# Narrower second parts for expert items: 32 rows in column strips in place of up to 64 rows in split parts

### What does this kernel compute?

```python
D_MODEL = D_FF = SEQ = 1024; N_EXPERTS, TOP_K, LIMIT, ALPHA = 32, 4, 7.0, 1.702
# h: the residual stream after the mixer;  u2 = rms_norm(h, norm2_g), 1024 tokens x 1024, float32
logits = u @ router_w + router_b
top_vals, top_idx = lax.top_k(logits, TOP_K)       # 4096 (token, expert) pairs over 32 experts
gates = softmax(top_vals)
# for each expert e, over its own tokens:
gu = u[tok] @ w_gu[e] + b_gu[e]                    # 1024 x 2048 weights
gate, up = minimum(gu[:, :D_FF], LIMIT), clip(gu[:, D_FF:], -LIMIT, LIMIT)
act = (up + 1) * gate * sigmoid(ALPHA * gate)
h[tok] += gates * (act @ w_down[e] + b_down[e])    # 1024 x 1024 weights
return rms_norm(h, final_g)
```

### What does the change do?

A second block holds at most 32 rows (`SUB`); a rest of 33 rows and more is an item of its own. The second block isn't split: its 32 rows are kept as plain float32 (`x2T`), and each of its matmuls writes 32 of the 128 partitions of a bank, so that four column strips hold four quarters of a group's 512 columns, straight from `raw`. A `raw` buffer is loaded again only when these products are made too. The first block's products are the ones of an item without a second block. The columns and rows of the weights are laid out in another order on the host, so that rows are turned by reading them with a stride and a 32x32 block transpose on VectorE turns the second block. The second block's rows are gathered and added as four quarters of a row, one in each strip.

```diff
-HALF_ROWS = P // 2
-ROWS = P + HALF_ROWS
+SUB = P // 4
-            "past": np.broadcast_to(np.arange(1, MOST, dtype=f) * P + HALF_ROWS, (P, MOST - 1)),
+            "past": np.broadcast_to(np.arange(1, MOST, dtype=f) * P + SUB, (P, MOST - 1)),
-            dve.scalar_tensor_tensor(out=few, in0=b, scalar=float(P + HALF_ROWS), in1=a, op0=ALU.is_le, op1=ALU.mult).then_inc(items, 1)
+            dve.scalar_tensor_tensor(out=few, in0=b, scalar=float(P + SUB), in1=a, op0=ALU.is_le, op1=ALU.mult).then_inc(items, 1)
...
-            def chunk(i, e, ch):
+            def chunk(i, e, ch, both, before):
                 sp.wait_ge(*low_done(i, ch - RAW))
+                sp.wait_ge(sub_made.sem, sub_made.at(before, 0) + both * ((ch - RAW) // 2 + 1))
...
-                    last = pe.transpose(x_ps[:, n, :], xg[b][:, n * P:(n + 1) * P], k.c["ident"])
+                    last = pe.transpose(x_ps[:, n, :], by_tile[:, n, :], k.c["ident"])
...
-            def second_block(ch):
-            def by_weights(i, ch):
...
+            def sub_gate_up(i, g):
+                if g == 0:
+                    pe.wait_ge(x2_turned.sem, x2_turned.at(i, 1))
...
+                out = acc[g % 2][1]
+                for q in range(4):
+                    pe.matmul(out[strip(q), 0:P], sel_sub, bias_sub[:, g * 512 + q * P:g * 512 + (q + 1) * P], start=True, stop=False)
+                for n in range(KT):
+                    w = raw[(2 * g + n // 4) % RAW]
+                    for q in range(4):
+                        last = pe.matmul(out[strip(q), 0:P], x2T[:, n, :], w[:, n % 4, q * P:(q + 1) * P],
+                                         start=False, stop=n == KT - 1)
+                last.then_inc(sub_made.sem, 1)
+
+            def sub_down(i, half):
+                pe.wait_ge(sub_acts.sem, sub_acts.at(i, 20 if half else 13))
+                for s in range(2):
+                    w, out = raw[(8 + 2 * half + s) % RAW], y2_sums[s]
+                    for n in range(4 * half, 4 * half + 4):
+                        for q in range(4):
+                            last = pe.matmul(out[strip(q), 0:P], a2T[:, n, :], w[:, n % 4, q * P:(q + 1) * P],
+                                             start=n == 0, stop=n == KT - 1)
+                last.then_inc(sub_made.sem, 1)
 
             def item(i, blocks):
                 pe.wait_ge(x_low.sem, x_low.at(i, 0))
+                pe.wait_ge(sel_ready.sem, sel_ready.at(i, 1))
+                for ch in range(8):
+                    products(i, ch)
+                    if ch % 2 == 1:
+                        if ch >= 3:
+                            turn_act(i, (ch - 3) // 2)
+                        if blocks == 2:
+                            sub_gate_up(i, ch // 2)
+                pe.wait_ge(a_low.sem, a_low.at(i, 2))
+                products(i, 8)
+                turn_next(i)
+                products(i, 9)
+                turn_act(i, 3)
                 if blocks == 2:
+                    sub_down(i, 0)
+                products(i, 10)
+                products(i, 11)
+                if blocks == 2:
+                    sub_down(i, 1)
```

More of the change, by code:

```diff
@@ L1373, in mix_and_route @@
     k.chain, k.e_ready, k.pairs_sent, k.slot_ready, k.scattered = chain, e_ready, pairs_sent, slot_ready, scattered
+    k.list_made = items
     PER = 2 * 14 + 1
@@ L1415, in mix_and_route @@
         si, pair_of, tokf = k.si, k.pair_of, k.tokf
-        at_slot = sb("at_slot", [P, ROWS])
-        held = sb("held", [P, ROWS])
+        at_slot = sb("at_slot", [P, 2 * P])
+        held = sb("held", [P, 2 * P])
         tokp = sb("tokp", [P, 1])
@@ L2016, in gather @@
 def gather(k, pool, b, index):
-    rows = slice(0, P) if b == 0 else slice(0, HALF_ROWS)
+    rows, places, most = (k.xg[0], k.u2_dram, SEQ) if b == 0 else (k.x2, k.u2_quarters, 4 * SEQ)
     pool.indirect_dma_start(
-        out=k.xg[b][rows, :], out_offset=None, in_=k.u2_dram,
+        out=rows[:, :], out_offset=None, in_=places,
         in_offset=bass.IndirectOffsetOnAxis(ap=index.bitcast(U32), axis=0),
[L2022 to L2031, removed]
+        bounds_check=most - 1, oob_is_err=False).then_inc(k.xg_loaded[b].sem, 16)
 def experts(nc, k):
     S = k.steps
-    H = HALF_ROWS
     raw_loaded = k.raw_loaded
@@ L2076, in experts @@
         mine = sb("pairs_mine", [P, 2, 2], I32)
[L2077 to L2084, removed]
-        ah, al = sb("ah", [P, KT, P], F32R), sb("al", [P, KT, P], F32R)
[L2086 to L2096, removed]
+        places = sb("places_next", [P, 1], I32)
+        xg, x2 = k.xg, k.x2
+        by_tile = xg[0].rearrange("p (m n) -> p n m", n=KT)
+        begin_at(nc, c, "xh", *STATIONARY)
+        xh, xl = sb("xh", [P, KT, P], F32R), sb("xl", [P, KT, P], F32R)
+        ah, al = sb("ah", [P, KT, P], F32R), sb("al", [P, KT, P], F32R)
+        sel = sb("sel", [P, P], F32R)
+        x2T, a2T = k.x2T, k.a2T
+        sel_sub, bias_sub = sel[:, 0:SUB].bitcast(F32), bias[:, :].bitcast(F32)
+        kinds, run = sb("kinds", [1, ITEMS]), sb("kinds_run", [1, ITEMS])
+        subs = sb("subs_ahead", [1, ITEMS + 1], I32)
+        tg = sb("tg", [P, 256])
+        uc = sb("uc", [P, 256])
+        av = [sb(f"av{p}", [P, 256]) for p in range(2)]
+        tg2 = sb("tg2", [P, 64])
+        uc2 = sb("uc2", [P, 64])
+        av2 = sb("av2", [P, 64])
+        y = sb("y", [P, D_MODEL])
+        y2 = sb("y2", [P, 2, P])
         acc = [[k.sums[:, 2 * s + b, :] for b in range(2)] for s in range(2)]
@@ L2100, in experts @@
         turned = a_ps[:, 0, :].rearrange("p (a b) -> p a b", b=P)
-        pairs = {(1, 0): k.sums[:, 2:4, :], (1, 1): a_ps[:, :, :],
-                 (2, 0): k.sums[:, 0:2, :], (2, 1): x_ps[:, :, :].rearrange("p (a n) b -> p a (n b)", a=2),
-                 (3, 0): k.sums[:, 2:4, :], (3, 1): a_ps[:, :, :]}
+        y2_sums = acc[0][1], a_ps[:, 1, :]
         block = c.enter_context(nc.Block(no_gpsimd_drain=True))
         count = lambda eng: eng.value_load(k.items[0:1, 3 * ITEMS:3 * ITEMS + 1], min_val=1, max_val=ITEMS - 2)
-        gate = lambda rows, b: mine[rows, b, 1:2].bitcast(F32)
+        kind = lambda eng, i: eng.value_load(k.items[0:1, ds(i + 2 * ITEMS, 1)], min_val=0, max_val=1)
+        subs_ahead = lambda eng, i: eng.value_load(subs[0:1, ds(i, 1)], min_val=0, max_val=ITEMS)
+        gate = lambda b: mine[:, b, 1:2].bitcast(F32)
+        strip = lambda q: slice(q * SUB, q * SUB + SUB)
         def low_done(i, ch):
@@ L2156, in _ @@
             pool.dma_start(ahead[:, 0, :], k.slot_table[0:P, :]).then_inc(y_stored.sem, 16)
-            pool.dma_start(ahead[0:H, 1, :], k.slot_table[P:P + H, :]).then_inc(y_stored.sem, 16)
-            pool.wait_ge(pairs_kept.sem, pairs_kept.at(0, 0))
-            pool.sem_inc(pairs_kept.sem, 1)
+            for q in range(4):
+                pool.dma_start(ahead[strip(q), 1, :], k.slot_table[P:P + SUB, :]).then_inc(y_stored.sem, 16)
+            pool.sem_inc(pairs_kept.sem, 2)
+            pool.sem_inc(rows_added.sem, rows_added.credit)
             with pool.Fori(0, items) as i:
-                pool.wait_ge(x_turned.sem, x_turned.at(i, 1))
-                gather_rows(k, pool, i)
-                pool.wait_ge(y_stored.sem, y_stored.at(i, 32))
+                pool.wait_ge(x_turned.sem, x_turned.at(i, 0))
+                pool.wait_ge(idx_loaded[0].sem, idx_loaded[0].at(i, 16))
+                pool.sem_inc(k.passed, 1)
+                gather(k, pool, 0, table[:, 0, 0:1])
+                pool.wait_ge(idx_loaded[1].sem, idx_loaded[1].at(i, 64))
+                pool.sem_inc(k.passed, 1)
+                pool.tensor_scalar(places[:, :], table[:, 1, 0:1], 4.0, k.c["quarter"], ALU.mult, ALU.add).then_inc(mine_ready.sem, 1)
+                pool.wait_ge(mine_ready.sem, mine_ready.at(i, 1))
+                pool.wait_ge(x2_turned.sem, x2_turned.at(i, 1))
+                pool.sem_inc(k.passed, 1)
+                gather(k, pool, 1, places[:, :])
+                pool.wait_ge(y_stored.sem, y_stored.at(i, 80))
                 pool.sem_inc(rows_added.sem, 1)
@@ L2169, in _ @@
                 pool.tensor_copy(mine[:, 0, :], ahead[:, 0, :])
[L2170 to L2173, removed]
+                pool.tensor_copy(mine[:, 1, 1:2], ahead[:, 1, 1:2])
+                pool.tensor_scalar(mine[:, 1, 0:1], ahead[:, 1, 0:1], 4.0, k.c["quarter"], ALU.mult, ALU.add).then_inc(mine_ready.sem, 1)
                 pool.wait_ge(mine_ready.sem, mine_ready.at(i, 2))
@@ L2177, in _ @@
                 pool.sem_inc(k.passed, 1)
-                pool.tensor_copy(ahead[:, 0, :], table[:, 0, :])
-                pool.tensor_copy(ahead[0:H, 1, :], table[0:H, 1, :]).then_inc(pairs_kept.sem, 1)
+                pool.tensor_copy(ahead[:, :, :], table[:, :, :]).then_inc(pairs_kept.sem, 1)
                 pool.wait_ge(pairs_kept.sem, pairs_kept.at(i, 2))
@@ L2182, in _ @@
                 fetch(pool, slot_of(pool, i + 2))
-                both = pool.value_load(k.items[0:1, ds(i + 2 * ITEMS, 1)], min_val=0, max_val=1)
```

(139 more changed lines are left out.)

333 lines of the change are left out of this document (89 added, 244 removed).

### Where does the old version spend its time?

The page is one execution under the profiler, slowest core; times in us unless marked ns, Lnnn a source line. Parts: engine busy times, 40 slices in busy tenths (PEclk is TensorE's granted clock), DMA queues, the critical chain, the costliest instruction groups (busy, mean ns, idle before and its releaser), DMA issues. The chain is left out here.

```text
span 2175.3 us, 36057 instructions
## 1 busy us (share of the span) xinstructions
PE 2119.3 (97%) x11252; PEld 1797.3 (83%) x11253; DVE 1711.1 (79%) x2143; ACT 1375.7 (63%) x1761; POOL 409.8 (19%) x433
## 2 busy tenths in 40 slices
PE   7999999989979999999999999999999999999997
PEld 7987777768759998888888889988889998888884
DVE  5426767787788778879879878779987779998897
ACT  4324655654566666767767767567776657777675
POOL 0000000003331111312212212212221113231120
PEclk9999999999979999999999999999999999999997
DMA  4111101317887778979979969779996669998897
GB/s 165 45 49 35 53 32 53 102 48 191 213 277 288 240 247 301 361 261 365 362 256 376 359 244 343 240 264 366 382 364 248 251 231 348 373 367 317 293 371 284
DMA packets 106209, 541.95 MB, mean 249 GB/s; under 512 B 19077, under 2 KB 29830, under 8 KB 51242
## 3 DMA queue, kind: packets, MB, share of 16 engines
q1 hardware_dynamic: 87578, 502.81, 62.5%
q0 software_dynamic: 18576, 38.41, 7.3%
HBM read 516.46 MB, written 39.37 MB: 256 GB/s over the span
## 5 line engine op out<-in xcount | busy, mean ns | idle before, releaser
L2517 DVE TENSOR_TENSOR wl<-raw,wh 128x2048 fp32r<-128x2048 f32 x423 | 958.5, 2285 | 40.7 <-PE sums L2276 26.9
L2380 ACT ACTIVATE wh<-raw 128x2048 fp32r<-128x2048 f32 x425 | 805.2, 1912 | 124.8 <-DMA raw<-in_w_experts 41.9
L2260 PE MATMUL sums<-wh,xx 128*128 128x512 f32 x832 | 325.9, 392 | 0.0
L2259 PE MATMUL sums<-wl,xx 128*128 128x512 f32 x832 | 325.6, 391 | 0.0
L2258 PE MATMUL sums<-wh,xx 128*128 128x512 f32 x832 | 325.3, 391 | 0.0
L2191 POOL DMA_INDIRECT h_dram<-y,pairs_mine x47 | 122.9, 2614 | 761.7 <-DVE y L2613 408.6
L2258 PE MATMUL sums<-wh,al 128*128 128x512 f32 x560 | 226.7, 405 | 0.8 <-DVE al L2604 0.6
L2260 PE MATMUL sums<-wh,ah 128*128 128x512 f32 x560 | 219.1, 391 | 0.0
L2259 PE MATMUL sums<-wl,ah 128*128 128x512 f32 x560 | 218.3, 390 | 0.0
L2259 PEld LDWEIGHTS sums<-wl,xx 128*128 128x128 f32 x832 | 156.8, 188 | 34.1
L2260 PEld LDWEIGHTS sums<-wh,xx 128*128 128x128 f32 x832 | 156.7, 188 | 33.4
(11 more groups left out here) (422 smaller groups left out, 4161.6 us busy)
## 6 DMA issues: line engine op xcount, KB each, us to landing
raw<-in_w_experts SPq DMA_DIRECT2D x426, 1024.0 KB, 6.9
raw<-in_w_chan SPq DMA_DIRECT2D x20, 512.0 KB, 3.3
o_gate<-in_x SPq DMA_DIRECT2D x8, 512.0 KB, 5.4
raw<-in_w_out SPq DMA_DIRECT2D x8, 512.0 KB, 4.4
ht<-in_x SPq DMA_DIRECT2D x8, 512.0 KB, 6.0
h_dram<-ht SPq DMA_DIRECT2D x8, 512.0 KB, 7.6
u_dram<-ut SPq DMA_DIRECT2D x8, 512.0 KB, 9.5
h_all<-h_dram SPq DMA_DIRECT2D x8, 512.0 KB, 7.3
```

The lines of the kernel that those rows point to most:

```text
L2259: pe.matmul(out, hi[:, n, :], w_lo[:, kk, :], start=False, stop=False)
L2260: last = pe.matmul(out, hi[:, n, :], w_hi[:, kk, :], start=False, stop=half == 1 and kk == 3)
L2380: nc.scalar.activation(wh[ch % HIGHS][:, :, :], raw[ch % RAW][:, :, :], ACT.Copy).then_inc(h_split.sem, 1)
L2517: dve.tensor_tensor(wl[ch % LOWS][:, :, :], raw[ch % RAW][:, :, :], wh[ch % HIGHS][:, :, :], ALU.subtract).then_inc(l_split.sem, 1)
```

### How long did it take before?

| | |
|---|---|
| time, median of 3 runs (lowest to highest) | 2183.87 us (2178.55 to 2186.20) |
| the profiled execution's own time | 2177.03 us |
| its span in the profile | 2175.3 us, mean granted TensorE clock 0.983 |
| TensorE matmuls busy | 2119.3 us, 97% |
| VectorE / ScalarE / GpSimd busy | 1711.1 / 1375.7 / 409.8 us |
| DMA, mean over the span | 249 GB/s |

### What was expected?

TensorE was taken to bound the expert stage. With k of 12 experts needing a second item, 11.5k - 9.5(12 - k) gave -30 us for four and -9 for five; it forecast 2163 us, between these, range 2110 to 2212.

### What happened to the run time?

Slower: a run takes 6.4% more time than it did.

The changed kernel takes 2318.77 us (median of 4 runs, 2315.50 to 2333.24) against 2181.70 us for the kernel before, measured beside it: a ratio of 1.0639, with a 95% interval of 1.0590 to 1.0689. It is 6.4% slower, 137 us; the profiled execution's span is 2313.8 us, 138.5 more than before.

What follows compares the result with a forecast made beforehand.

Steps and rivals of the forecast that it cites:

- The raw buffers held longer and more work on GpSimd should cost a few us at most, since a chunk has over 4 us in such an item: Weight chunk loads in items with a second block: longer-held buffers and added GpSimd work cost a few us at most.
- The time of the second block's products, 14 us, from eight router products in 0.57 us: Expert stage, each item with a second block: 208 float32 matmuls take 14.8 us at the router's rate, taken as 14.
- The saving of 9.5 us for each second block: Each item keeping a second block: about 35 + 14 = 49 us in place of 58.5, 9.5 less.
- The price of an expert that needs a second item, 11.5 us: Experts with 33 to 64 rows over 128: a second item makes 70 us for 58.5, 11.5 more each.
- How many experts they are: Of the 12 items with a second block, four or five exceed 160 rows and need a second item.

### Why was the prediction wrong?

It forecast 2163 us, 21 less than before, and 2110 to 2212 as the range; the kernel took 2318.8, 137 more than before. The main cause is that the weight buffers are now held for the products of the second block (the at most 32 rows that an item has beyond its 128), so that the next loads start late, and ScalarE's work stands behind them. With the same products reading a table that is never reloaded, and no wait of the loads for them, the kernel took 2178.0 us, 140.8 less. By the two traces 131.0 us of that lie in the items, from the first add of results to the last; 5.7 are a later list of items in one trace.

- **The step that failed: "The raw buffers held longer and more work on GpSimd should cost a few us at most, since a chunk has over 4 us in such an item".** The hold measured 131 us, 14.6 for each of nine second blocks. The argument asked whether the DMA engines have time enough, which they had (they stood at 0 GB/s several times in each such item). It didn't ask what the engines do in order: gate and up are made in four groups g of 512 columns; ScalarE splits weight chunk 2g+6 (of the item's 12, counted from 0) before the SiLU of group g, and this chunk now can't be loaded before the second block's products of group g are done. With the SiLU put first in these items alone the kernel took 2247.3 us, 71.5 less; the rest stays with loads that start late. With three quarters of the second block's product time left out and the hold kept, these items still took 55.7 us, and 49.0 with all products and no hold.
- **The time of the second block's products, 14 us, from eight router products in 0.57 us:** right, by the same form of product. They take 12.4 us in an item, and without the hold the whole second block costs 14.5 us over its item and the single one after it. The Trainium skill, page "TensorEngine Tiling (Array Packing)", section "Key Properties", says that tiles of the array work independently and that a change of tiling mode drains TensorE; 208 products in 12.4 us are 0.06 us each, and the 2.1 us over the products' own time leave room for little draining. No run times a drain by itself.
- **The saving of 9.5 us for each second block:** mis-sized. It set the time of the item alone, 58.5 us, against 35 us for a single one, and took the item after it for a usual one. The 34.05 us that it read for an item without a second block was such an item after one: these are 1.7 us shorter than other single items in the kernel before (34.1 against 35.8), and 3.2 us longer with the new second block and no hold (39.0). Over the pair the old second block cost 21.2 us and the new one 14.5 without the hold: 6.7 saved.
- **The price of an expert that needs a second item, 11.5 us:** by the same slip too low. With only the list's limit changed in the old kernel, three experts cost 43.4 us, 14.5 each.
- **How many experts they are:** guessed at four or five, and it was 3 of 12. The rows couldn't say it. With three, the prediction's own sum gives 3 x 11.5 less 9 x 9.5, 51 us less than before; the wrong guess brought the forecast nearer to what was measured, by luck.
- **Not seen at all:** the first item starts later. VectorE gives the loads of that item leave only after GpSimd's preparations; from the making of the list to the first add it takes 61.7 us, and 48.9 before. Moving GpSimd's signal ahead brought it to 52.5 us, without a shorter run to show for it.

The traces close the account. From the first add of results to the last the old kernel took 1476.7 us. With only the new list it took 1519.5, 42.8 more. With the new second blocks too, and no hold, it took 1462.6, 56.9 less. With the hold it took 1593.6, 131.0 more. That makes 116.8. The first item's later start is 12.8, the list was ready 7.2 us later (620.7 against 613.5), and the end took 1.7 longer: 138.5 us, the difference of the two profiled spans. The list was also ready 0.7 to 5.0 us later in the other runs, the old kernel with the new list among them; the cause of that stays open.

Even without the hold there was next to nothing to win for these inputs, 2178.0 against 2179.8 us: the items together were 14.2 us shorter than before, and the first one came 12.6 us later.

### What carries over to other kernels?

When a new reader is hung on a buffer of a prefetch ring, write down for one turn when the buffer is let go now, which load that starts, and which instruction of an in-order engine stands first in line for that load; everything queued behind it, however ready, has the load's time in its path. A ring with spare bandwidth can still bind, through the order of its consumers. And price a variant of a loop turn over the turn and its neighbour together, since work slips across the mark from which one measures.

### What did the runs show of the hardware?

Float32 products of 128x128 into 32 columns, in four column strips, ran at 0.06 us each: 208 of an item in 12.4 us. With the hold left out, TensorE's granted clock stayed at 1.00 through eight of nine items made of them and of full-width products. In the ninth it was 0.94, after a stop of 6.2 us, and 0.74 in the 10 us behind the stop. In the changed kernel, with stops of about 2 us every 10.5 us, it was 0.91 to 0.99 on average in such items, so that of its two levels, 2.4 and 1.2 GHz, some of the time went by at the lower.

A 1 MB load issued to idle DMA engines at 966.53 us let the split that waited for it start 4.9 us later. In the single items that follow an item with a second block the DMA engines moved 376 to 386 GB/s in the changed kernel, and 327 in one such item without the hold: they catch up on the late loads there. It costs little there: these items take 39.3 us, and 39.0 without the hold.
